# Attention logits of the first four token tiles, issued for two heads at a time

**Profile.** The page is one execution under the profiler, slowest core; times in us unless marked ns, Lnnn a source line. Parts: engine busy times, 40 slices in busy tenths (PEclk is TensorE's granted clock), DMA queues, the critical chain, the costliest instruction groups (busy, mean ns, idle before and its releaser), DMA issues. The chain is left out here.

```text
span 2812.4 us, 36016 instructions
## 1 busy us (share of the span) xinstructions
PE 2694.6 (96%) x12868; PEld 2167.2 (77%) x12868; DVE 1822.2 (65%) x2888; ACT 1115.7 (40%) x2094; POOL 1231.5 (44%) x774
## 2 busy tenths in 40 slices
PE   6999999999899999999989999999997999999997
PEld 5677877778678888888766788777786888888886
DVE  4469865583766666666654799555738656666566
ACT  4336434573523222333343364346745322223223
POOL 1228510340566544565433284104316554466555
PEclk8999999989999999999999999999999999999999
DMA  4102320423111211111321123105231111111113
GB/s 135 45 23 83 112 68 25 143 89 105 45 61 53 67 45 45 46 59 60 129 95 30 31 83 120 53 25 156 87 109 45 60 60 45 45 60 45 60 60 127
DMA packets 186881, 199.30 MB, mean 71 GB/s; under 512 B 19312, under 2 KB 162800, under 8 KB 186496
## 3 DMA queue, kind: packets, MB, share of 16 engines
q1 hardware_dynamic: 180992, 176.63, 20.1%
q10 hardware_dynamic: 5760, 20.97, 1.9%
HBM read 158.78 MB, written 38.80 MB: 70 GB/s over the span
## 5 line engine op out<-in xcount | busy, mean ns | idle before, releaser
L2259 POOL TENSOR_TENSOR ring_lo<-ring_sum,ring_hi 128x512 fp32r<-128x512 f32 x200 | 305.7, 1545 | 474.6 <-ACT ring_hi L2347 474.6
L2481 PE MATMUL ps<-form_hi,ring_hi 128*128 128x512 f32 x1232 | 484.7, 393 | 23.9 <-POOL ring_lo L1512 20.2
L2481 PE MATMUL ps<-form_lo,ring_hi 128*128 128x512 f32 x1232 | 482.9, 392 | 0.0
L2481 PE MATMUL ps<-form_hi,ring_lo 128*128 128x512 f32 x1232 | 482.6, 392 | 0.0
L901 PE MATMUL ps<-act_hi,whi 128*128 128x512 f32 x960 | 395.1, 412 | 9.2 <-ACT smr L441 8.4
L901 PE MATMUL ps<-act_lo,whi 128*128 128x512 f32 x960 | 378.4, 394 | 0.0
L901 PE MATMUL ps<-act_hi,wlo 128*128 128x512 f32 x960 | 378.4, 394 | 0.0
L2347 ACT ACTIVATE ring_hi<-ring_sum 128x512 fp32r<-128x512 f32 x200 | 125.3, 633 | 629.2 <-DVE ring_sum L2557 629.0
L2569 DVE TENSOR_TENSOR yacc<-yacc,ps 128x1024 f32<-128x1024 f32 x176 | 214.8, 1220 | 243.7 <-PE ps L2507 243.7
L1316 DVE TENSOR_SCALAR_CACHE_REDUCE ties<-score,kth 128x384 uint8<-128x384 f32 (+5 forms) x396 | 348.4, 942 | 4.8
L604 POOL TENSOR_TENSOR wlo<-raw,whi 128x1024 fp32r<-128x1024 f32 x56 | 137.1, 2448 | 407.7 <-ACT whi L646 407.7
(11 more groups left out here) (319 smaller groups left out, 4712.8 us busy)
## 6 DMA issues: line engine op xcount, KB each, us to landing
raw<-in_w_in SPq DMA_DIRECT2D x56, 512.0 KB, 3.8
ff_raw<-in_w_gate SPq DMA_DIRECT2D x22, 1024.0 KB, 5.3
ff_raw<-in_w_up SPq DMA_DIRECT2D x22, 1024.0 KB, 5.3
ff_raw<-in_w_down SPq DMA_DIRECT2D x22, 1024.0 KB, 5.1
proj_scratch<-stage ACTq DMA_DIRECT2D x40, 512.0 KB, 2.7
wc<-proj_scratch SPq DMA_DIRECT2D x14, 1280.0 KB, 6.7
xmid_scratch<-xres SPq DMA_DIRECT2D x16, 512.0 KB, 2.6
resid<-xmid_scratch SPq DMA_DIRECT2D x16, 512.0 KB, 6.5
```

Source lines behind the costliest of these rows:

```text
L2259: pool.tensor_tensor(flat_form(ring_lo[slot]), src, flat_form(ring_hi[slot]).bitcast(F32), ALU.subtract)\
L2481: mm = pe.matmul(ps[:, product_bank(r, i), :], w[:, k], a[:, k], start=(k == 0 and m == 0), stop=(k == 3 and m == 2))
```

**Timings so far.**

- median of three runs: 2816.55 us (2812.12 to 2816.98)
- profiled execution: 2814.2 us, span 2812.4 us
- granted TensorE clock, mean: 0.977
- TensorE busy: 2694.6 us, 96%
- VectorE busy: 1822.2 us, 65%
- GpSimd busy: 1231.5 us, 44%
- ScalarE busy: 1115.7 us, 40%

**Task.**

```python
dots = jnp.einsum('bthd,bsd->bths', qib.astype(f32), k_idx_f) * (IDX_DIM ** -0.5)
score = jnp.einsum('bth,bths->bts', wb.astype(f32), jax.nn.relu(dots))
score = jnp.where(causal[None], score, -jnp.inf)
_, sel = lax.top_k(score, top_k)
...
logits = jnp.einsum('bthd,btkhd->bthk', qb.astype(f32), k_sel.astype(f32)) * (d ** -0.5)
logits = jnp.where(valid[:, :, None, :], logits, -jnp.inf)
p = jax.nn.softmax(logits, axis=-1)
return jnp.einsum('bthk,btkhd->bthd', p, v_sel.astype(f32))
```

**Patch.** For steps 0 to 15 (tiles 0 to 3), the even step issues the logits of two heads, one after the other, and the odd step issues none. Head 2j of a pair uses rows 0-63 of the array and head 2j + 1 rows 64-127, and each writes a bank of its own. The pair waits until the maxima of all steps before it have been taken; the single logits waited for those up to two steps back. Tiles 4 to 7 stay as they were. The turning of the weights, the values and the other engines' programs are not touched.

```diff
@@ a_tensor
+                def two_logits(m):
+
+                    c, h = divmod(m, AH)
+                    pe.wait_ge(*c_max(L, m))
+                    for i in range(2):
+                        q = slice(HD * i, HD * i + HD)
+                        pe.matmul(dots(m + i)[:, 0:width[c]], aq[q, h // 2, c * P:(c + 1) * P], ak[q, h // 2, 0:width[c]],
+                                  start=True, stop=True).then_inc(c_qk.sem, 1)
+
...
                     if 2 <= k < N_PAIRS + 2:
                         turn_weights(k - 2)
-                    if k < N_PAIRS:
+                    if k < 4 * AH:
+                        if k % 2 == 0:
+                            two_logits(k)
+                    elif k < N_PAIRS:
                         logits(k)
```

**Effect.** New time over old: 0.9953, so close to no change.

| | before | after |
|---|---|---|
| median of six runs | 2812.38 us (2805.52 to 2816.98) | 2800.14 us (2788.57 to 2803.45) |
| ratio after / before | | 0.9953, 95% interval 0.9938 to 0.9967 |
| span of the profiled execution | 2812.4 us | 2800.6 us |
| TensorE busy | 2694.6 us | 2685.7 us |
| granted TensorE clock, mean | 0.977 | 0.975 |

The kernel is faster by 0.47%, by the ratio: 13.2 us of 2812.38 us, with an interval of 9.3 to 17.4 us (the two medians alone differ by 12.2 us). Three more runs of the kernel before brought its median down from 2816.55 us to 2812.38 us.

A forecast was written before the change was run, and what follows sets the result against it. The prediction took TensorE to bound the changed stage: 11.7 us saved over two layers, a little added by matmul forms and a little lost to waits, counted as 11 us off 2816.55 us, giving 2805.5 us, range 2800 to 2811 us.

The forecast's parts named there:

- TensorE sets the pace, so that time taken off it moves the end: Where the change acts, TensorE is busy all 50 us from 400 to 450 us, so saving its time moves the kernel's end.
- The second head is nearly free: In a pair on rows 0-63 and 64-127, both heads stream together: 1.13 against 1.12 us at 512 columns.
- One head's logits cost 0.41, 0.63, 0.84 and 1.05 us at the four widths: TensorE time saved per second head: 2.93 us over four widths, 5.9 us a layer, 11.7 us in two layers.
- a change between forms of matmul adds a little: At the second head, a saved change between forms of matmul adds a little to the 11.7 us; no size given.
- New waits take a little back: At even places the pair waits for the maximum of the head just before; with the small addition, 11 us remain.
- The path to a slower kernel: In tiles 2 and 3 and beside the search, TensorE stalls 1.2 us at 14 even places: 2823 us; slower had chance 0.03.

**Why the prediction had the direction right and the size too small.**

**The main cause of the result.** The change takes 14.9 us off TensorE in the stage where TensorE has no idle time, 7.50 us in the first layer and 7.43 us in the second, counted from the first logits to those of step 16 (a step is one head of one token tile; the even steps now issue the logits of two heads, the odd steps none). Of this, 8.6 us come from the second head streaming beside the first on the other half of the array's rows: with both matmuls of a pair put on rows 0-63 the stretch was longer again by just these (4.34 and 4.27 us), and the kernel took 2806.15 us. The other 6.3 us are what a 64-row matmul between 128-row matmuls costs beside its columns, 0.39 us for each of the 16 odd steps that no longer issue one.

**TensorE sets the pace, so that time taken off it moves the end: right.** TensorE is busy for all 50 us from 400 to 450 us before and after. The changed kernel is 1.58 us ahead at its first logits and 9.22 us at the first logits of the second layer, so what the first layer saved arrives there whole. Kernels with pairs only in steps 0 to 7, beside VectorE's search for the 256th largest score, and only in steps 8 to 15, behind it, saved 2.93 and 4.56 us of the first layer's stretch, and the sum is the whole 7.50 us; nothing was absorbed by VectorE's search.

**The second head is nearly free: right.** Two heads of 512 columns last 1.13 us and one 1.12 us. The Trainium skill, page "TensorEngine Tiling (Array Packing)", Key Properties, says that different tiles can load weights and multiply in parallel; the trace agrees, with 1.13 us on different rows against 1.98 us on the same rows.

**One head's logits cost 0.41, 0.63, 0.84 and 1.05 us at the four widths, 11.7 us in all, and a change between forms of matmul adds a little: the step that failed.** The time that was read off for one head ran from the logits' start to the projection's start. It left out the time in front of the logits. In the kernel before, the turning of the softmax weights (their transposes, on 128 rows) is followed by the logits (64 rows) only 0.20 us later; without the logits the projection follows it after 0.03 us, and its own second matmul comes 0.03 us sooner. At step 3 this makes 0.61 us in place of the 0.41 us counted, and over the 16 odd steps the count is short by 3.2 us: 14.9 us measured against 11.7 us. The prediction called that term "a little" and set the loss to new waits against it, so that 11 us were left. How much of the fixed cost is the change of form was measured with the last 64 columns of the second head's logits left for the odd step: over 64 rows this costs 0.55 us each time, over 128 rows 0.23 us, so that 0.33 us is the change between the two forms of the array. Behind another 64-row matmul a 64-row matmul showed no fixed cost: with both of a pair on rows 0-63, 128 more columns cost 0.22 us and nothing beside. The same page and section of the Trainium skill states that a change of the tiling mode drains TensorE; the trace fits it: the weight load of the 64-row matmul behind the turning starts with its own matmul (both at 424.80 us), while that of a 128-row one at an odd step starts 0.11 us ahead (415.87 against 415.98 us).

**New waits take a little back: wrong, none did.** The pair at an even step waits until VectorE has taken the row maximum of the step just before it. The maximum of step 9 ends 1.3 us ahead of the pair of step 10, the smallest margin of all pairs and a little smaller than the 1.6 us of before, and TensorE shows no wait in this part of either layer. The path to a slower kernel, a stall of 1.2 us at each of 14 even steps, didn't open anywhere.

**The forecast time, 2805.5 us, with 2800 to 2811 us.** The measured 2800.14 us is just inside the lower edge, and the ratio on the later median of the kernel before gives 2799.2 us, outside. Two things add up. The change gained 13.2 us where 11 us were forecast, and the forecast started from 2816.55 us, a median of three runs that was high by 4 to 5 us: six runs gave 2812.38 us, and 25 more runs of it on one chip 2811.6 us, spread from 2808.49 to 2817.35 us. The range allowed for the size of the gain and hardly for its base.

**Where the two profiled executions differ by less than 14.9 us.** Their spans differ by 11.8 us. The changed kernel leads by 16.6 us at the logits of step 16 in the second layer (1811.45 against 1828.10 us), of which 1.6 us were there before the first logits, but only by 9.2 us at the first matmul of the feed-forward part of that layer (2107.86 against 2117.11 us) and by 11.8 us from 2162 us on (its time) to the end. The 7.4 us lost between the attention and the feed-forward part go with the granted clock in the stage between them: there the clock is at half for 30.7 us in the changed kernel and for 13.7 us in the kernel before. In these windows of the changed kernel (sum of the stretch, busy time of TensorE, its weight loads, VectorE, ScalarE and GpSimd, then clock, DMA share, GB/s) the clock is at half, 1.2 of 2.4 GHz, all through:

```profile
1902.00:1912.00 10.00, 9.27 (x55) 6.88 (x56) 0.79 (x3) 5.03 (x15) 2.81 (x4) 0.50 1.10 287
...
1942.00:1952.00 10.00, 10.00 (x62) 8.44 (x61) 6.39 (x16) 4.87 (x13) 1.26 (x2) 0.50 0.65 185
```

In the kernel before the windows around its first two such spells in that stage are at 0.70 and 0.84:

```profile
1918.00:1928.00 10.00, 8.62 (x64) 6.30 (x65) 1.08 (x3) 5.96 (x16) 3.46 (x7) 0.70 1.00 260
...
1948.00:1958.00 10.00, 7.53 (x46) 6.66 (x44) 9.50 (x19) 7.49 (x26) 5.99 (x5) 0.84 0.39 135
```

It isn't a cost that the change is shown to bring. In its first layer the kernel before has a window at 0.50 as well:

```profile
570.00:580.00 10.00, 10.00 (x60) 8.80 (x60) 6.75 (x18) 4.27 (x7) 2.14 (x3) 0.50 0.65 185
```

Nor is it the same from one kernel to the next: of the other profiled executions, the one with pairs only in steps 8 to 15 has two such spells of 13.7 us in its second layer, the one with pairs only in steps 0 to 7 has them in its first, and the one with 64 columns over 128 rows has none longer than 6.8 us in this stage. Six runs of the changed kernel have mean clocks from 0.974 to 0.981, 25 runs of the kernel before 0.975 to 0.979. Whether the new moments at which this stage starts make the slow spells more or less likely was not tried and stays open.

**What to carry to other kernels.**

Where TensorE sets the pace, two products with a contraction of 64 belong side by side on the two halves of the rows: the second cost about 0.01 us here. Beyond that, count the places at which a 64-row matmul stands between 128-row matmuls, for each cost about 0.4 us here apart from its columns; read the cost of such a place from the last matmul before it to the second one after it, not from its own start. Before a forecast of half a per cent, ask how far the median of three runs can be trusted, and widen the range by it.

**What the runs showed of the hardware that was not expected.**

A float32 matmul of 64 columns costs 0.55 us of TensorE's time on 64 rows between 128-row work, and 0.23 us on all 128 rows: using fewer rows more than doubles its price. Behind another 64-row matmul on the same rows it showed no such price: 0.22 us for each 128 columns, which is their streaming. The weight load of the 128-row one began 0.11 us ahead of its matmul, while the matmul before was running; the load of the 64-row one behind a 128-row matmul began together with its own matmul, at 424.80 us.

One kernel's time moves by 0.3 to 0.5% from run to run, and in the changed kernel the fastest run has the highest clock and the slowest run the lowest: the changed kernel took 2788.57 us at a mean granted clock of 0.981 and 2803.45 us at 0.974. This is as much as the whole change, so that the stretch inside one trace (84.47 and 84.54 us against 91.97 us) tells more of the change than six whole runs.
